# Expert weights issued ahead of the output projection, x regrouped by eights, accumulator products spread

### What does this kernel compute?

```python
merged = g_dn * y_dn + g_mla * y_mla
x = x + gt1 * (merged @ w_out[l])
h = rms_norm_2(x, g_ffn[l]) * (1.0 + sc2) + sh2
x = x + gt2 * expert_choice_ffn(h, w_router[l], w_gate[l], w_up[l], w_down[l])

def expert_choice_ffn(h, w_router, w_gate, w_up, w_down):
    cap = CAPACITY_FACTOR * s // N_EXPERTS            # 32 tokens for each of 16 experts
    aff = jax.nn.softmax((h @ w_router).astype(jnp.float32), axis=-1)
    gate, idx = lax.top_k(aff.transpose(0, 2, 1), cap)
    xe = jnp.take_along_axis(h, idx_flat[..., None], axis=1).reshape(bsz, N_EXPERTS, cap, d)
    hid = jax.nn.silu(jnp.einsum('becd,edf->becf', xe, w_gate)) * jnp.einsum('becd,edf->becf', xe, w_up)
    ye = jnp.einsum('becf,efd->becd', hid, w_down) * gate[..., None].astype(h.dtype)
    out = jnp.zeros_like(h).at[jnp.arange(bsz)[:, None], idx_flat].add(ye.reshape(bsz, N_EXPERTS * cap, d))
```

### Which lines change?

Six expert pieces are issued before the loads of `w_out`, and a seventh after a wait for the gated heads but also before them; before, three were issued ahead and four in between. x is copied by eights into `xp`, chunk by chunk, on GpSimd (the last copy on ScalarE), and the four ScalarE passes that make the normed rows read `xp` in order. The square passes write their unused output into `mt`. The products that put x into the accumulator banks are one, two and one at three points in place of two and two, and twelve of the sixteen unread products and the four later ones are gone; four remain.

```diff
--- before.py
+++ after.py
@@ -2652,23 +2652,15 @@
         for w in t_o:
             e.wait_ge(*w)
         e.dma_start(rw[:, :, :], A["w_router_2"][0].rearrange("(k p) n -> p k n", p=P)).then_inc(rw_in, 16)
-        for n_ in range(3):
+        for n_ in range(6):
             load_expert(e, n_)
+        e.wait_ge(*t_gated)
+        load_expert(e, 6)
     sp.raw(early_experts)
 
-    def next_experts(c):
-
-        def run(e):
-            if c == 2:
-                e.wait_ge(*t_gated)
-            for n_ in ((3, 4), (5,), (6,))[c]:
-                load_expert(e, n_)
-        return {0: run} if c < 3 else None
-
-
     xr = place("xr", [P, KT, SEQ], F32, offset=F0 + 8192)
-    jx = place("jx", [P, TT, D], F32, offset=F0 + 16384)
-    cur = place("cur", [E, 2, SEQ], F32, offset=F0 + 16384)
+    xp = place("xp", [P, TT, D], F32, offset=F0 + 16384)
+    cur = place("cur", [E, 2, SEQ], F32, offset=F0 + 8192)
     mk_ = place("mk_", [E, SEQ], F32, offset=sbuf_at["rope2"] + 1024)
     act.do(lambda e: e.activation(small[:, 177:178], neg_half[:, 0:1], ACT.Exp))
 
@@ -2679,6 +2671,8 @@
                 e.wait_ge(S["dve_evac"], ev_r + c)
             else:
                 e.wait_ge(gates_in, 32)
+            if c > 1:
+                e.wait_ge(*t_sq[2 * c - 3])
             cs = slice(c * 256, (c + 1) * 256)
             ch.link(e.tensor_tensor(mt[:, c % 2, :, :], G[u][:, :].rearrange("p (t n) -> p t n", t=TT),
                                     gt[:, 0:1, cs].broadcast_to((P, TT, 256)), ALU.mult))
@@ -2693,12 +2687,22 @@
         for t_ in range(TT):
             cs = slice(c * 256, (c + 1) * 256)
             if c < 3:
-                t_sq.append(act.do(lambda e, t_=t_: e.activation(jx[:, t_, cs], x[:, t_, cs], ACT.Square,
+                t_sq.append(act.do(lambda e, t_=t_: e.activation(mt[:, c % 2, t_, :], x[:, t_, cs], ACT.Square,
                                                                  accum_out=ssq[:, t_, c:c + 1]), t_in, t_merged))
             else:
                 t_sq.append(dve.do(lambda e, t_=t_: e.tensor_tensor_reduce(
-                    out=jx[:, t_, cs], in0=x[:, t_, cs], in1=x[:, t_, cs], scale=1.0, scalar=0.0,
+                    out=mt[:, 1, t_, :], in0=x[:, t_, cs], in1=x[:, t_, cs], scale=1.0, scalar=0.0,
                     op0=ALU.mult, op1=ALU.add, accum_out=ssq[:, t_, c:c + 1]), t_in, t_merged))
+
+    def regrouped(c, t_, t_in):
+
+        out = xp[:, t_, :].rearrange("p (h q) -> p h q", h=KT)[:, :, c * 32:(c + 1) * 32]
+        from_ = x[:, t_, c * 256:(c + 1) * 256].rearrange("p (q h) -> p h q", h=KT)
+        if c == 3 and t_ == 1:
+            t_xp[t_].append(act.do(lambda e: e.activation(out, from_, ACT.Copy), t_in, t_merged))
+        else:
+            t_xp[t_].append(pool.do(lambda e: e.tensor_copy(out, from_), t_in, t_merged))
+    t_xp = {0: [], 1: []}
 
     def raw_features(c, t_in):
 
@@ -2727,9 +2731,9 @@
             unread(e, X[3], n)
         pe.raw(run)
 
-    def residual_in(half):
-
-        for c in (2 * half, 2 * half + 1):
+    def residual_in(*chunks):
+
+        for c in chunks:
             tok = pe.do(lambda e, c=c: e.matmul(G[c][:, :].rearrange("p (t n) -> p t n", t=TT), ident[:, :],
                                                 x[:, :, c * 256:(c + 1) * 256], start=True, stop=False), t_x1)
         return tok
@@ -2757,7 +2761,7 @@
             return ins
         return part
     first_out = chunk_in_parts(cols(A["w_out_2"][0]), [out_part(range(0, 4)), out_part(range(4, 6)), out_part(range(6, 8))],
-                               dve_chunk=residual(0), dve_links=1, by_dve=True, split_at=None, beside=next_experts(0))
+                               dve_chunk=residual(0), dve_links=1, by_dve=True, split_at=None)
     next(first_out)
     merged_features(3, t_merge[3])
     next(first_out)
@@ -2766,15 +2770,19 @@
         pass
     for c in range(1, 4):
         gemm(1, cols(A["w_out_2"][0], first=c * 256), tm_chunk(h_hi, h_lo), dve_chunk=residual(c), dve_links=1,
-             follow=2 if c < 2 else 0, beside=next_experts(c))
+             follow=2 if c < 2 else 0)
         if c:
             row_squares(c - 1, (S["dve_evac"], ev_r + c))
             raw_features(c - 1, (S["dve_evac"], ev_r + c))
+            for t_ in range(TT):
+                regrouped(c - 1, t_, (S["dve_evac"], ev_r + c))
         if c > 1:
             router_part(c - 2)
     t_x1 = dve_evacs()
     row_squares(3, t_x1)
     raw_features(3, t_x1)
+    for t_ in range(TT):
+        regrouped(3, t_, t_x1)
     router_part(2)
     t_log = router_part(3)
     residual_in(0)
@@ -2797,17 +2805,13 @@
 
     x_hi, x_lo = (buf[:, :, :].rearrange("p k t -> p (k t)").rearrange("p (t d) -> p t d", t=TT) for buf in (h_hi, h_lo))
 
-    eights_of = lambda v_: v_.rearrange("p (h q) -> p h q", h=KT)
-    by_eights = lambda v_: v_.rearrange("p (q h) -> p h q", h=KT)
-
     def rows_hi(t_):
-        act.do(lambda e: e.activation(eights_of(x_hi[:, t_, :]), by_eights(x[:, t_, :]), ACT.Copy, scale=rs[:, t_:t_ + 1]), t_rs, all_used())
+        act.do(lambda e: e.activation(x_hi[:, t_, :], xp[:, t_, :], ACT.Copy, scale=rs[:, t_:t_ + 1]), t_rs, all_used(), *t_xp[t_])
 
     def rows_lo(t_):
-        tn = act.do(lambda e: e.activation(eights_of(xn[:, t_, :]), by_eights(x[:, t_, :]), ACT.Copy, scale=rs[:, t_:t_ + 1]), t_rs)
-        x_read[t_] = tn
+        tn = act.do(lambda e: e.activation(xn[:, t_, :], xp[:, t_, :], ACT.Copy, scale=rs[:, t_:t_ + 1]), t_rs, *t_sq[-1:])
         return pool.do(lambda e: e.tensor_tensor(x_lo[:, t_, :], xn[:, t_, :], x_hi[:, t_, :].bitcast(F32), ALU.subtract), tn)
-    t_rows, x_read = {}, {}
+    t_rows = {}
     rows_hi(0)
     l3 = lambda t_: X[2 + t_][:, 0:E]
     col3 = lambda v_: v_.rearrange("p (t a) -> p t a", a=1).broadcast_to((P, TT, E))
@@ -2827,8 +2831,8 @@
     t_aff = dve.do(lambda e: e.tensor_tensor(a0, a0, col3(sm[:, 2, :]), ALU.mult), t)
     for t_ in range(TT):
         tp = pe.do(lambda e, t_=t_: e.transpose(X[1][0:E, t_ * P:(t_ + 1) * P], a0[:, t_, :], ident[:, :]), t_aff, xfree[1])
-    t_held = residual_in(1)
-    unread_in_X(16)
+    residual_in(1, 2)
+    unread_in_X(4)
     t = dve.do(lambda e: e.tensor_copy(cur[:, 0, :], X[1][0:E, 0:SEQ]), tp, *cap_free)
     xfree[1] = t
 
@@ -2845,7 +2849,7 @@
     t = dve.do(lambda e: e.tensor_tensor_scan(ps, mk_[:, :], zr[:, :], 0.0, ALU.add, ALU.add), t_mk, t_z0r)
     for t_ in range(TT):
         tp = pe.do(lambda e, t_=t_: e.transpose(X[0][:, t_ * E:(t_ + 1) * E], ps[:, t_ * P:(t_ + 1) * P], ident[0:E, 0:E]), t, xfree[0])
-    unread_in_X(4)
+    t_held = residual_in(3)
     t = dve.do(lambda e: e.tensor_tensor(a1, X[0][:, 0:TT * E].rearrange("p (t n) -> p t n", t=TT), mkT, ALU.mult), tp, t_mkT)
     xfree[0] = t
 
@@ -2922,7 +2926,6 @@
                 e.wait_ge(*t_rows[1])
             elif i == 21:
                 e.wait_ge(*t_held)
-                e.wait_ge(*x_read[1])
             load_expert(e, i)
         for n_ in range(NSLOT, SINGLE):
             e.wait_ge(e_used, n_ - NSLOT + 1)
```

### Where does the old version spend its time?

The page is one execution under the profiler, slowest core; times in us unless marked ns, Lnnn a source line. Parts: engine busy times, 40 slices in busy tenths (PEclk is TensorE's granted clock), DMA queues, the critical chain, the costliest instruction groups (busy, mean ns, idle before and its releaser), DMA issues.

```text
span 1727.0 us, 34156 instructions
## 1 busy us (share of the span) xinstructions
PE 1515.3 (88%) x14322; PEld 1318.9 (76%) x14322; DVE 875.6 (51%) x1233; ACT 665.7 (39%) x898; POOL 148.3 (9%) x189
## 2 busy tenths in 40 slices
PE   9999999999998999999999999899998555565556
PEld 8999999988998999998898899688974332333333
DVE  5776466645676756665576689866641000000001
ACT  5444454435435445543555845435442000000001
POOL 5900000000000000000106002040010000000000
PEclk9999999999999999999999999899999788877878
DMA  7665656774743766666454254002899999999996
GB/s 253 228 221 187 199 160 180 217 268 154 262 149 122 268 214 165 188 180 216 138 164 148 82 164 147 26 27 76 314 396 418 432 428 434 427 432 431 430 430 286
DMA packets 238194, 417.13 MB, mean 242 GB/s; under 512 B 13731, under 2 KB 213994, under 8 KB 228074
## 3 DMA queue, kind: packets, MB, share of 16 engines
q1 hardware_dynamic: 237881, 414.62, 66.4%
q10 hardware_dynamic: 176, 0.53, 0.1%
HBM read 414.07 MB, written 1.06 MB: 240 GB/s over the span
## 4 chain that ended last, share of the span: by engine, by line
PE 61%; issue 28%; DVE 5%; ACT 4%; DMA 2%; POOL 1%; SPq 0%; DVEq 0%; ACTq 0%; POOLq 0%
PE bank_sums L440 9%; PE bank_sums L441 9%; PE bank_sums L442 9%; PE bank_sums L456 3%; PE bank_sums L458 3%; PE bank_sums L457 3%; PE bank_sums L1147 2%; PE bank_sums L1148 2%; PE bank_sums L1149 2%; ACT w_hi L243 1%; PE bank L1994 1%; PE bank_sums L468 1%; PE bank_sums L470 1%; PE bank_sums L469 1%; PE bank_sums L1994 1%
## 5 line engine op out<-in xcount | busy, mean ns | idle before, releaser
L250 DVE TENSOR_TENSOR w_lo<-w_raw,w_hi 128x2048 fp32r<-128x2048 f32 (+2 forms) x178 | 402.1, 2262 | 227.2 <-ACT w_hi L243 226.9
L243 ACT ACTIVATE w_hi<-w_raw 128x2048 fp32r<-128x2048 f32 (+2 forms) x178 | 333.6, 1879 | 150.0 <-DMA w_raw<-in_ffn_w_down_dram 47.8
L440 PE MATMUL bank_sums<-h_hi,w_hi 128*128 128x256 f32 x1152 | 324.6, 282 | 6.0 <-DVE h_lo L650 3.7
L442 PE MATMUL bank_sums<-h_hi,w_lo 128*128 128x256 f32 x1152 | 323.7, 281 | 0.0
L441 PE MATMUL bank_sums<-h_lo,w_hi 128*128 128x256 f32 x1152 | 323.6, 281 | 0.0
L2876 PE MATMUL bank<-w_exp_four,xeT 128*32 128x256 f32 x1600 | 139.3, 520 | 116.4 <-DMA w_exp_four<-in_w_gate_dram 63.5
L440 PEld LDWEIGHTS bank_sums<-h_hi,w_hi 128*128 128x128 f32 x1152 | 217.6, 189 | 7.3 <-issue 7.3
L442 PEld LDWEIGHTS bank_sums<-h_hi,w_lo 128*128 128x128 f32 x1152 | 220.5, 191 | 0.0
L441 PEld LDWEIGHTS bank_sums<-h_lo,w_hi 128*128 128x128 f32 x1152 | 217.1, 188 | 0.0
L2876 PEld LDWEIGHTS bank<-w_exp_four,xeT 128*32 128x32 f32 x1600 | 68.8, 147 | 184.9 <-issue 115.7
L3039 DVE TENSOR_TENSOR hx<-sg,bank 128x256 f32<-128x256 f32 x16 | 6.7, 422 | 282.4 <-ACT sg L3009 282.4
(11 more groups left out here) (587 smaller groups left out, 3081.6 us busy)
## 6 DMA issues: line engine op xcount, KB each, us to landing
w_exp_four<-in_w_up_dram SPq DMA_DIRECT2D x13, 4096.0 KB, 33.3
w_exp_four<-in_w_down_dram SPq DMA_DIRECT2D x13, 4096.0 KB, 33.6
w_exp_four<-in_w_gate_dram SPq DMA_DIRECT2D x12, 4096.0 KB, 34.9
w_raw<-in_ffn_w_gu_dram SPq DMA_DIRECT2D x88, 512.0 KB, 5.1
w_raw<-in_w_in_dram SPq DMA_DIRECT2D x54, 512.0 KB, 4.8
w_mod<-in_w_mod_dram SPq DMA_DIRECT2D x24, 1024.0 KB, 8.4
w_raw<-in_ffn_w_down_dram SPq DMA_DIRECT2D x44, 512.0 KB, 4.4
w_raw<-in_mem_w_kv_dram SPq DMA_DIRECT2D x32, 512.0 KB, 4.6
```

The costliest lines, as they stand in the source:

```text
L243: e.activation(whi[slot][:, 0:w], raw[slot][:, 0:w], ACT.Copy).then_inc(S["hi_ready"], 1)
L250: e.tensor_tensor(wlo[slot][:, 0:w], raw[slot][:, 0:w], whi[slot][:, 0:w].bitcast(F32), ALU.subtract).then_inc(S["lo_ready"], 1)
L440: e.matmul(dst, whi[slot][:, lo:hi_], bh[:, k, :], start=begin, stop=False)
L442: ins = e.matmul(dst, wlo[slot][:, lo:hi_], bh[:, k, :], start=False, stop=end)
```

### How long did it take before?

| | |
|---|---|
| time, median of 3 runs | 1721.89 us (1718.8 to 1723.64) |
| profiled execution, its own time | 1728.77 us |
| span of the profiled execution | 1727.0 us |
| TensorE busy | 1515.3 us (88%) |
| VectorE busy | 875.6 us (51%) |
| ScalarE busy | 665.7 us (39%) |
| GpSimd busy | 148.3 us (9%) |
| bytes moved | 417.13 MB, mean 242 GB/s |

### What happened to the run time?

Run time went up by 0.58%.

The changed kernel took 1732.9 us (median of 6 runs, 1732.03 to 1737.29) against 1722.77 us before (median of 6, 1718.41 to 1727.12): ratio 1.0058, 95% interval 1.0039 to 1.0078. It is about 10 us slower, and outside the forecast range.

What follows compares the result with a forecast made beforehand. The DMA engines were taken to bound the kernel from 1219 us on. 1721.9 us plus 5 for a new hole less 1.7 gave 1725.2, stated as 1724.5 us as a small dip may also close; range 1718 to 1731.

Steps and rivals of the forecast that it cites:

- only idle DMA time counts from the first expert issue on: From 1219 us to the end the DMA engines bound the kernel, so only their idle time counts, before and after.
- The mechanism of the hole: Late projection weights hold ScalarE and VectorE; the last DeltaNet chunk ends 5.5 us later; the queue runs dry 5 us.
- The delay of the first chunk: Seven pieces ahead (7.3 MB, 18 us) make the projection's first weights land near 1241 us instead of 1235.38 us.
- the late token choice adds nothing: The token choice comes 5 us late, but behind a DMA backlog late by as much, so it adds nothing.
- The 1.7 us won from the row passes and the spread products: Shorter row passes (about 4 us), spread products (0.7 us) close the DMA hole from 1285 to 1290 us: 1.7 back.

### Why was the prediction wrong?

The main cause: seven expert pieces of 1 MB were put ahead of the output projection's weights in one DMA queue. The projection's first chunk then began to be split 27.0 us after the first expert issue and not 16.2 us. ScalarE and VectorE stood in order behind that split with the merges that TensorE needed, TensorE stopped, the last projection weights and all later expert pieces could not be issued, and the DMA engines, which bound the kernel from there to the end, were idle for 10.2 us between 1240 and 1255 us. The changed kernel took 1732.9 us, the kernel before 1722.77 us (1721.87 us in the runs beside the experiments). Putting back the issue order alone gave 1719.96 us; putting the new order alone into the kernel before gave 1734.51 us.

- **That only idle DMA time counts from the first expert issue on: right.** The expert layer moves its bytes at 430 GB/s in both kernels. Against that rate the five windows from 1285 to 1310 us in the changed kernel (360, 349, 374, 385, 295 GB/s, mean 353) are short by 77/430 x 25 = 4.5 us; those from 1280 to 1305 us before (403, 229, 431, 424, 351, mean 368) by 3.6 us. So 10.2 + 4.5 - 3.6 = 11.1 us, of the 11.5 us that the stretch from the first expert issue to the end grew.
- **The mechanism of the hole: right.** The late first chunk, the split that ScalarE and VectorE wait for in order, the last DeltaNet half chunk behind a merge, the last projection weights behind that chunk and a queue run dry are all in the trace. With the split put behind the merges, all else as changed, the hole near 1242 us vanished and the kernel took 1725.89 us.
- **The delay of the first chunk: this step failed, by its size.** The prediction took bytes over rate from the first issue (seven pieces, 18 us at 400 GB/s) and put the delay at 5.6 us; it was 10.8 us. The sum left out how long the first piece takes: it landed after 8.7 us, not 2.6, behind a megabyte of DeltaNet weights and the router's weights that were issued just ahead of it and landed only at 1215.0 and 1215.6 us. Each further piece came 2.5 to 2.7 us later. So the seventh landed 24 us after the first issue, and the projection's chunk was ready at 27.0. The trace of before had it: the pieces issued there from 1219.2 us on took 7.2 to 11.8 us to land, and the same sum for that kernel (three pieces and the chunk, 4.2 MB, 10.5 us) falls 5.7 us short of its 16.2 us, where the forecast for the changed kernel, 21.8 us, fell 5.2 us short of 27.0 us. For the same reason the queue ran dry 31 us after the first issue (near 1242 us), where the forecast had 27; with the slower clock of the next point added, it was fed again after 41 us, where the forecast had 32: a hole of 10.2 us and not 5. With five pieces ahead in place of seven the chunk came at 21.2 us and the kernel took 1727.74 us: the delay, and with it the loss, grows with the pieces ahead.
- **A term that was missing: TensorE's clock.** TensorE was idle for 11.2 us, until 1244.8 us. Its granted clock had fallen to 0.50 (1.2 GHz) by 1240 us and stayed there until 1250 us, though TensorE was busy throughout from 1245 us on. So the last DeltaNet half chunk and its transposes took 6.36 us and not 3.88 us, with 0.21 us from product to product in place of 0.12. That is 2.5 us more, for which the prediction had no term: 10.8 + 2.5 = 13.3 us, by which x was late (66.4 against 53.1 us from the first expert issue). The table of states in the Trainium skill's "TensorE: Matmul & The Clock Gate", section "What's actually happening", has 1.2 GHz for an idle array. The trace agrees, with 0.50 from 1240 us, while TensorE was idle.
- **That the late token choice adds nothing, as the DMA backlog is late by as much: wrong.** x was 13.3 us late, the DMA stream only 10.2 us, so the backlog of transfers at the token choice was some 3 us smaller than before.
- **The 1.7 us won from the row passes and the spread products: right in size in the trace, but not kept.** The four passes fell from about 2.2 us each to about 1.14 us; with the spread products that took 4.0 us off the stretch from the finished x to the next expert issue, where the forecast had 4.7. How much of it each of the two made was not measured. With the old issue order and all else as changed, the five windows around the token choice move 408 GB/s, short by 22/430 x 25 = 1.3 us against 3.6 before, a gain of 2.3 us; the measured ratio is 0.9991 (0.9974 to 1.0008), which cannot tell it from nothing. In the changed kernel the smaller backlog ate it.

The order within the queue bears on the late chunk. The Trainium skill's "DMA: Bandwidth & Descriptors", section "Queues, rings and completion order", says that on each DMA engine descriptors are consumed in ring order. The trace agrees: the seven expert pieces landed in order of issue up to 1235.3 us, and the projection's chunk, issued at 1220.6 us, was there only at 1238.28 us. The same page of the Trainium skill says in a note in the section "Anatomy of one DMA — SWDGE (gpsimd) path" that DMA engines do not wait on semaphores, and that any such wait happens on the issuing sequencer before dispatch. The trace agrees here as well, for transfers issued by SyncE: while SyncE waited to issue the last projection weights, until 1251.1 us, no expert piece behind them went out, and the DMA engines moved 3 GB/s from 1245 to 1250 us.

### What carries over to other kernels?

In a kernel bound by DMA, a transfer moved ahead in a shared queue gains only if the queue would otherwise be idle; here it was not, and the transfer behind it, which fed the engines that free the next buffers, paid 2.9 us for each megabyte. Size such a delay from the issue-to-landing times of the same kind of transfer in the trace, the first piece's included, with what is already in the queue ahead of it, and not from the moved bytes over bandwidth alone. And look at which in-order engine stands at the delayed data: a split that stands ahead of unrelated merges turned a late load into a stop of four engines.

### What did the runs show of the hardware?

The first 1 MB expert piece, issued right behind a megabyte of DeltaNet weights and the 64 KB of the router, took 8.7 us to land (7.2 us in the trace of before), while each further megabyte of the stream added 2.5 to 2.7 us. A single issue on SyncE took 7.29 us in the changed kernel, where many others take 0.4, with five expert pieces and the projection's first chunk not yet landed (timeline of the SyncE queue):

```profile
1224.72 7.29 SPq L226 DMA_DIRECT2D w_raw<-in_w_out_dram  x1
```

Whether the queue could take no more was not tested.

GpSimd's two copies of 128x256 by eights took 3.32 us while VectorE made a 2.29 us low part beside them (from 1260.31 us), and the next two, from 1264.57 us, 1.37 us with VectorE idle. The first two in the timeline of GpSimd in the changed kernel:

```profile
1260.46 3.32 POOL L2704 COPY xp<-x 128x256 f32<-128x256 f32 x2 [16.59 <-DVE x L2679]
```

VectorE's own 2.29 us was what it takes elsewhere. With five pieces ahead the pair took 3.32 us again beside such a low part; with the old issue order, where the next low part began 1.2 us after the pair, it took 1.41 us. Why GpSimd slowed was not taken apart.
